# An encoder layer on 8 cores: w_down cast to bf16 in scratch memory early, w_up loaded in 32 pieces

**Profiler page.** How to read it: one execution, slowest core, us unless ns; L and a number is a source line. 1 busy time by engine, 2 the same in 40 slices (tenths; PEclk the granted TensorE clock), 3 DMA queues, 4 the chain that set the end, 5 groups by cost and what they waited for, 6 DMA issues and landing times.

```text
span 2458.3 us, 43617 instructions; the slowest of 8 cores (2442.8 to 2458.3 us)
## 1 busy us (share of the span) xinstructions
PE 2373.1 (97%) x13872; PEld 1166.8 (47%) x14132; DVE 1282.9 (52%) x2277; ACT 911.2 (37%) x1950; POOL 587.9 (24%) x671
## 2 busy tenths in 40 slices
PE   6999999999999899999989999899999999999999
PEld 3554444445555455555544444344444444444444
DVE  4776666667775466666658987422131313222131
ACT  5665555556655445555531111212020302112020
POOL 2762051601110133433347775200000000000000
PEclk9999999999999999999999999999999999999999
DMA  7775566676859997798999999972111120202100
GB/s 225 185 195 102 126 130 135 150 151 123 146 125 187 173 191 163 160 244 203 218 210 316 306 319 328 248 143 60 41 46 51 36 86 9 77 27 60 43 26 35
DMA packets 348882, 356.47 MB, mean 145 GB/s; under 512 B 210100, under 2 KB 289460, under 8 KB 345812
## 3 DMA queue, kind: packets, MB, share of 16 engines
q1 hardware_dynamic: 312212, 274.99, 42.6%
q0 software_dynamic: 36448, 78.66, 16.7%
HBM read 217.45 MB, written 141.62 MB: 146 GB/s over the span
## 4 chain that ended last, share of the span: by engine, by line
PE 84%; DMA 5%; ACT 3%; issue 3%; SPq 2%; DVE 2%; POOL 0%; ACTq 0%; DVEq 0%; POOLq 0%
PE p_b L1209 18%; PE p_b L1220 18%; PE p_b L1129 14%; PE p_b L1172 12%; PE p_b L1169 7%; PE p_b L1184 5%; PE p_b L949 3%; PE p_b L999 3%; PE p_b L1196 3%; DMA y<-t_xr 2%; DMA t_xt<-x 1%; DVE t_stb L1412 1%; ACT t_sqj L1242 1%; ACT t_gk L1292 1%; DMA t_h2Tt<-sH 1%
## 5 line engine op out<-in xcount | busy, mean ns | idle before, releaser
L1129 PE MATMUL p_b<-t_wt,t_hT 128*128 128x512 bf16 x2001 | 445.6, 380 | 12.8 <-ACT t_wt L1237 5.9
L1209 PE MATMUL p_b<-t_h2Tt,t_wup 128*128 128x512 bf16 x2008 | 443.9, 381 | 5.6 <-DMA t_h2Tt<-sH 3.5
L1220 PE MATMUL p_b<-t_wdn,t_upT 128*128 128x512 bf16 x2006 | 441.0, 379 | 2.2
L1363 ACT ACTIVATE t_rl<-p_b 128x512 f32<-128x512 f32 x256 | 152.7, 597 | 674.4 <-PE p_b L1209 671.5
L1172 PE MATMUL p_b<-t_hT,t_wt 128*128 128x512 bf16 x1478 | 350.5, 381 | 5.9 <-issue 2.2
L1597 DVE TENSOR_TENSOR t_upT<-t_rl 128x512 bf16<-128x512 f32 x256 | 177.2, 693 | 275.0 <-ACT t_rl L1363 275.0
L1209 PEld LDWEIGHTS p_b<-t_h2Tt,t_wup 128*128 128x128 bf16 x2048 | 200.9, 98 | 247.4 <-issue 7.6
L1129 PEld LDWEIGHTS p_b<-t_wt,t_hT 128*128 128x128 bf16 x2048 | 199.7, 98 | 246.6 <-issue 14.7
L1220 PEld LDWEIGHTS p_b<-t_wdn,t_upT 128*128 128x128 bf16 x2048 | 200.4, 98 | 241.6
L1603 DVE TENSOR_TENSOR t_x<-p_b,t_x 128x512 f32<-128x512 f32 x64 | 44.3, 692 | 392.2 <-PE p_b L1220 392.2
L1412 DVE TENSOR_REDUCE t_stb<-t_sqb 128x4 f32<-128x512 f32 (+2 forms) x292 | 181.7, 636 | 62.3 <-ACT t_sqb L1258 56.6
(11 more groups left out here) (121 smaller groups left out, 2401.2 us busy)
## 6 DMA issues: line engine op xcount, KB each, us to landing
sGT<-t_gob POOLq DMA_DIRECT2D x192, 128.0 KB, 4.5
t_gr<-sGT SPq DMA_DIRECT2D x64, 384.0 KB, 12.4
t_xt<-x SPq DMA_DIRECT2D x32, 512.0 KB, 5.0
t_xr<-x SPq DMA_DIRECT2D x32, 512.0 KB, 14.1
y<-t_xr SPq DMA_DIRECT2D x32, 512.0 KB, 12.5
t_x<-y SPq DMA_DIRECT2D x32, 512.0 KB, 4.1
y<-t_x SPq DMA_DIRECT2D x32, 512.0 KB, 2.9
sKB<-t_sst SPq DMA_DIRECT2D x96, 128.0 KB, 3.1
```

Source lines behind the costliest of these rows:

```text
L1129: h = pe.matmul(bank[b][:, 0:n], lhsT=src[:, kc, 128 * u.s:128 * u.s + 128], rhs=w[:, kc, 0:n], start=kc == 0, stop=kc == 7)
L1209: h = pe.matmul(bank[b][:, :], lhsT=wup[:, kc, c * 128:(c + 1) * 128], rhs=h2Tt[t % 2][:, kc, :], start=kc == 0, stop=kc == 7)
L1220: h = pe.matmul(bank[b][:, :], lhsT=upT[:, c, s * 128:(s + 1) * 128], rhs=wdn[:, c, half * 512:(half + 1) * 512], start=c == 0, stop=c == 31)
L1363: act.activation(out=rl[n % 2][:], in_=bank[n % 3][:, :], func=AF.Relu).then_inc(s_relu, 1)
```

**Old kernel.**

| what | value |
|---|---|
| time, three runs | 2462.64, 2752.49, 2771.84 us |
| the profiled execution's own time | 2459.43 us |
| its span on the slowest core (of 2442.8 to 2458.3 us) | 2458.3 us |
| PE (TensorE matmul) busy | 2373.1 us, 97% |
| DVE, ACT, POOL busy | 52%, 37%, 24% |
| DMA packets' bytes, mean rate | 356.47 MB, 145 GB/s |
| software queue (GpSimd's) | 78.66 MB, 16.7% of 16 engines |
| mean granted TensorE clock, this core | 0.993 |

**Computes.**

```python
h = rms_norm(x, g_mix)
proj = h @ w_in                                # q/k/v of branches A and B, q of M, gate logits
oa = banded_attention(qa, ka, va, ...)         # windowed, |t - s| <= 128
ob = dilated_attention(qb, kb, vb, ...)        # 3 groups, dilation 1, 4, 16
om = memory_attention(qm, mk, mv)              # 256 memory tokens
y_br = jnp.einsum('nsbc,bcd->nsbd', branches, w_branch)
gates = jax.nn.sigmoid(gate_logits + b_gate)
x = x + jnp.sum(gates * y_br, axis=2) @ w_out
h2 = rms_norm(x, g_mlp)
x = x + jnp.square(jax.nn.relu(h2 @ w_up)) @ w_down   # w_up 1024 x 4096, w_down 4096 x 1024
```

**Patch.** w_down is now rounded into a scratch tensor `WD` by 32 more casting DMAs of 128 rows, one every 6 projection units or so, and `dnload` reads bf16 from there. w_up is loaded in 32 pieces of 256 KB (one `kc` of one quarter): the 16 of the first two quarters are spread over merge steps 42 to 63, those of the last two stand at the first eight "up" chunks, in front of the transposing load of the second tile, which moves from chunk 3 to chunk 9.

```diff
-UP_STEPS = (45, 51, 57, 60)
+UP_FIRST = 42
...
+    WD = dt_s("sWD", [4096, D])
...
         late_p = {132 + 12 * i: i for i in range(14)}
+        late_p.update({101 + 6 * i + (i % 2 == 0): 26 + i for i in range(32)})
...
-                if m in UP_STEPS:
-                    put("upload", UP_STEPS.index(m))
+                if m >= UP_FIRST:
+                    for p in range(16 * (m - UP_FIRST) // (n_m - UP_FIRST), 16 * (m + 1 - UP_FIRST) // (n_m - UP_FIRST)):
+                        put("upload", p // 8, p % 8)
...
+                if t == 0 and c < 8:
+                    put("upload", 2, c)
+                    put("upload", 3, c)
...
-                if c == 3 and t + 1 < NTT:
+                if c == (9 if t == 0 else 3) and t + 1 < NTT:
                     put("hload", t + 1)
...
-                    q.wait_ge(s_wup[c // 8], 16)
+                    q.wait_ge(s_wup[c // 8], 128)
...
-                    else:
+                    elif i < 26:
                         r0 = 256 * (i - 22)
                         pool.dma_start(out=WOUT[r0:r0 + 256, :], in_=w_out_d[r0:r0 + 256, :]).then_inc(s_late[1], 16)
+                    else:
+                        r0 = 128 * (i - 26)
+                        pool.dma_start(out=WD[r0:r0 + 128, :], in_=w_dn_d[r0:r0 + 128, :]).then_inc(s_late[1], 16)
...
-                                   in_=w_dn_d[256 * i:256 * (i + 1), :].rearrange("(c p) n -> p c n", p=128)
+                                   in_=WD[256 * i:256 * (i + 1), :].rearrange("(c p) n -> p c n", p=128)
...
-                    q.wait_ge(s_late[1], 160)
+                    q.wait_ge(s_late[1], 672)
...
-                    i, = key
+                    i, kc = key
...
-                    sp.dma_start(out=wup[:, :, 1024 * i:1024 * (i + 1)],
-                                 in_=WU[:, 1024 * i:1024 * (i + 1)].rearrange("(kc p) n -> p kc n", p=128)
-                                 ).then_inc(s_wup[i], 16)
+                    sp.dma_start(out=wup[:, kc, 1024 * i:1024 * (i + 1)],
+                                 in_=WU[128 * kc:128 * (kc + 1), 1024 * i:1024 * (i + 1)]).then_inc(s_wup[i], 16)
```

**Outcome.** Run time stayed within half a per cent, up by 0.48%.

The changed kernel takes 0.48% longer: ratio 1.0048 to the kernel before, 95% interval 1.0035 to 1.0061, so the loss is clear of noise, though far from 2%. The medians of all 19 runs of each are 2479.31 us and 2464.74 us; they include runs in which one die was slowed down, which the ratio leaves out. The forecast was 2456 us, with nothing slower than 2480.

A forecast was written before the change was run, and what follows sets the result against it. Where the change acts last, from the merge into the MLP, DMA was taken as full and TensorE nearly so. 2462.6 - 8 (waits and clock) + 2 (casts) = 2456.6 us; predicted 2456 us, range 2440 to 2480.

The forecast's parts named there:

- 4 MB, 13 us at 325 GB/s, needed after 27.6 us, so it should be hidden: MLP head: the moved half of w_up loads in 13 us, before its first use after 16 chunks, even beside w_down's loads.
- A third to a half of 19 us comes back in the merge: 8 us.: From the merge into the MLP: of 19 us of PE waits and lost clock, 8 us were to come back.
- small pieces avoid bursts: Merge into MLP: with w_up cut into 256 KB pieces, gate rows and row stores meet no 2 MB burst.
- Nothing can be gained after the head.: After the MLP's head: PE is busy 751 of 758 us at full clock, so no gain there.
- The casts cost 2 us.: Projections: the 32 new casts nearly fill the DMA in places; 2 us for late stores and weight loads.
- 79 GB/s: Projections: traffic of the new casts, 16.8 MB in and 8.4 MB out over some 320 us, on top of 139 GB/s.
- The rival in the forecast: Casts fill the DMA, store buffers stall, some five late weight loads cost 5 to 10 us each: about 2490 us; chance 0.05.

**Why the prediction was wrong.**

The forecast was 2456 us, 6.6 us below the 2462.6 us of before; the change made the kernel slower by 0.48% (ratio 1.0048, 1.0035 to 1.0061), some 12 us. That lies inside the forecast range, but on the other side of the kernel before. By stages, on the mean of the eight cores: 4.5 us more before the merge, 10.1 less in the merge, 17.9 more in the MLP's head, 0.9 less after it, 11.4 more in all. The forecast had +2, -8, nothing and nothing.

**The main cause.** PE waits 12.7 to 19.1 us, 15.8 on the mean of the eight cores, for the third quarter of w_up at the MLP's head (the first tile's 32 "up" chunks), and never did before. The stretch from the first "up" to the first "down" matmul grew from 55.9 to 73.8 us on the mean core. With only the fourth quarter left at the head, the third loaded in the merge and everything else as in the change, no core waited for w_up, the stretch took 56.2 us and the ratio to the kernel before fell to 1.0016 (1.0003 to 1.0029). Some 2 of the 17.9 us, what is left beside the wait of 15.8, are put down to the clock that the pause costs. These are windows of core 0 of the changed kernel (length, busy PE, PEld, DVE, ACT, POOL; PEclk, DMA share, GB/s):

```profile
1590.00:1600.00 10.00, 5.17 (x24) 2.15 (x22) 2.77 (x4) 2.39 (x4) 1.45 (x2) 0.94 0.98 280
1600.00:1610.00 10.00, 0.00 (x0) 0.00 (x0) 0.00 (x0) 0.00 (x0) 0.00 (x0) 0.50 1.22 297
1610.00:1620.00 10.00, 8.68 (x30) 3.50 (x31) 1.71 (x3) 1.79 (x3) 1.30 (x2) 0.71 0.92 227
1620.00:1630.00 10.00, 10.00 (x48) 4.55 (x47) 3.83 (x6) 3.59 (x6) 1.59 (x3) 1.00 0.82 266
```

PE idles from 1595.2 to 1611.3 us; the granted clock is 0.50, the 1.2 GHz level, all through 1600 to 1610 us, 0.71 in the next 10 us and 1.00 from 1620 on. The Trainium skill says the same in "TensorE: Matmul & The Clock Gate", Part 1, where an idle array falls to 1.2 GHz; the trace agrees with its 0.50.

**The step that failed: "4 MB, 13 us at 325 GB/s, needed after 27.6 us, so it should be hidden".** The cost of this half was put at nothing, and it was 17.9 us. The need was right: PE ran 27.98 us of "up" and then stopped. The supply was wrong in three points.
- Start. The pieces stand behind the last stores of h2 in SyncE's queue; on core 0 the first was issued at 1574.87 us, 7.7 us after the head began at 1567.2. That alone makes PE wait little: with w_down's loads put behind w_up's the pieces still started 6.4 us after the head began, and PE waited at most 1.8 us. No run moved the start alone.
- Rate. I gave the 4 MB the whole 325 GB/s. They shared it with w_down's loads, the last stores and the loads that follow: from first issue to PE's restart at 1611.3 us are 36 us, not 13, and in them core 0 moved 10.38 MB at 286 GB/s. With w_down's loads put behind w_up's, two cores waited 1.8 and 1.4 us for w_up and six not at all, and its pieces landed in 6.8 us (core 0) in place of 19.5. The bf16 loads of w_down are lighter, as forecast, but not light: from 1560 to 1640 us the software queue took 57.0% of the DMA engines' time before (core 2, 7.39 MB) and 29.1% after (core 0, 7.34 MB). With w_down read in float32 as before, the wait rose to 36.3 us on core 0 and the stretch to 92.2 us. The Trainium skill has the principle in "DMA: Bandwidth & Descriptors", section "Issuing engines are not separate DMA queues": DMAs issued by different engines run on the same 16 DMA engines and interleave. The trace agrees, with the 6.8 and 19.5 us.
- Order. I treated the half as one block. The change alternates pieces of the third and the fourth quarter, so the third is complete only with the 15th of 16 pieces. With the third quarter's eight pieces first, the stretch took 65.4 us in place of 73.8 and the wait 4.8 to 10.4 us.

The three act on one delay, and their sizes need not add.

**"A third to a half of 19 us comes back in the merge: 8 us."** Right in mechanism and nearly in size: the merge went from 292.8 to 282.7 us on the mean core, 10.1 us. The reason I gave beside it, that small pieces avoid bursts, is not borne out: with all 32 pieces in the merge it took 297.8 us, longer than the 292.8 us with the four loads of 2 MB. What helps is that bytes leave (282.7 us with 16 pieces in the merge, 286.2 with 24, 297.8 with 32), not that the rest is cut.

**"Nothing can be gained after the head."** Held: the rest took 832.5 us against 833.4. The 7 us by which PE seemed short of full there, 751 of 758, were no hole: the stretch lasted 832.5 us on that core too, with fewer matmul records in its trace (3428 in those 758 us, against 3514 on core 0 of the changed kernel, where PE is busy for all 758).

**"The casts cost 2 us."** Too small, though not the cause of the loss. The two stages before the merge are 4.5 us longer on the mean core with them. With the casts alone added to the kernel before they are 6.3 us longer, and with the casts alone taken out of the changed kernel 6.5 us shorter. In six different kernels with the casts they were 0.9 to 7.6 us longer than before, so the price is some 5 us by estimate, and its exact size stays open: the time of the kernel with the casts alone is not measurably longer (ratio 1.0018, 0.9989 to 1.0047). Taking them out does not pay, since w_down must then be read in float32 at the head: that kernel has the ratio 1.0096. The forecast also added 79 GB/s, read and written bytes together, to a rate in which the profile counts a cast by what it writes (14 loads of 512 KB in bf16 make 7.3 of the 7.39 MB of the software queue before). The rate rose from 139 to 172 GB/s, and the DMA share from 0.64 to 0.92.

**The rival in the forecast** had the casts fill the DMA, stall the store buffers and reach 2490 us. Its mechanism is there in small. The stores land later (5.9 us in place of 2.5 for one kind, core 0 in both kernels), VectorE waits up to 6.8 us for one of them, and PE's wait behind it goes from 0.3 to 1.8 us on the mean core. But its size was wrong, and most of the loss came from a place that the forecast had called safe.

**What to carry to other kernels.**

When a load is moved from a full stretch to a later one, add up all that is wanted in the later stretch by its deadline, also from other queues, and start the clock at the place in the issuing queue: with w_down's loads out of the way the 4 MB came at most 1.8 us late, and beside them 16 us. Place only what has slack there: the third quarter had none. The fourth had, but with it alone at the head w_down's own loads came late and 7.5 us were lost in the next stage. None of the variants was faster than the kernel before; their ratios are 1.0016 to 1.0096. And order pieces by when they are needed: a semaphore that counts all eight pieces opens with the last, so alternating two groups makes the earlier nearly as late as the later.

**What was not expected of the hardware.**

While the transposing load of the second tile is in flight together with w_down's loads, the bytes moved fall though the DMA engines look fuller. With w_down's loads held back to chunk 14, core 1 had this (windows as above; the last two numbers are the DMA share and GB/s):

```profile
1590.00:1600.00 10.00, 10.00 (x48) 4.54 (x47) 3.88 (x6) 3.58 (x6) 4.29 (x6) 1.00 1.30 123
1600.00:1610.00 10.00, 10.00 (x48) 4.52 (x47) 3.79 (x7) 3.58 (x6) 3.66 (x6) 1.00 1.26 158
```

Core 0 of the same run moved 391 GB/s at a share of 1.03 in 1590 to 1600 us, with its transposing load issued by 1573.9 us; core 1's took from 1575.9 to 1603.1 us to issue and 45.0 us to land. With only the fourth quarter at the head, the rate fell to 91 GB/s at a share of 1.38 on core 1 between 1600 and 1610 us, again while that load was out. That the two kinds of load hinder each other is read from these overlaps; no run took the transposing load away, so it is not shown. It is not the whole story either, as the two overlapped in part on the quick cores too. In the run with w_down held back, the transposing load took 10.5 to 11.8 us to issue on cores 0, 2, 5 and 7 and 27.3 to 33.4 us on the others. These four, which lost little or nothing, were the ones of each neighbouring pair (0 and 1, 2 and 3, and so on) that began the MLP first, each by its own trace; whether the pair matters was not tried either.
